# One opening stage in place of three, ahead of a hybrid decoder's first heads

**Profiler page.** The page is one execution under the profiler, slowest core; times in us unless marked ns, Lnnn a source line. Parts: engine busy times, 40 slices in busy tenths (PEclk is TensorE's granted clock), DMA queues, the critical chain, the costliest instruction groups (busy, mean ns, idle before and its releaser), DMA issues. The chain is left out here.

```text
span 4492.4 us, 58269 instructions
## 1 busy us (share of the span) xinstructions
PE 4079.9 (91%) x23602; PEld 2521.3 (56%) x23602; DVE 1704.5 (38%) x3829; ACT 945.0 (21%) x1526; POOL 146.9 (3%) x67
## 2 busy tenths in 40 slices
PE   5899989999899899799999999999999997899896
PEld 2475665857555555454565656566565655344443
DVE  2364554637321321212243333424141425444442
ACT  2232332322210110111222222222222222000111
POOL 0000000000000000000000000000000000000000
PEclk8899989999899899899999999999999998999897
DMA  4001020000614524400101010101010103889886
GB/s 107 10 6 44 6 44 5 19 26 6 184 31 164 168 53 157 117 31 2 47 19 38 19 38 19 38 22 38 22 59 0 59 19 106 278 283 305 285 293 219
DMA packets 251328, 380.32 MB, mean 85 GB/s; under 512 B 23433, under 2 KB 154318, under 8 KB 248362
## 3 DMA queue, kind: packets, MB, share of 16 engines
q1 hardware_dynamic: 190934, 186.91, 14.5%
q10 hardware_dynamic: 51408, 157.31, 10.3%
q0 software_dynamic: 8720, 32.38, 2.1%
HBM read 328.96 MB, written 114.56 MB: 99 GB/s over the span
## 5 line engine op out<-in xcount | busy, mean ns | idle before, releaser
L484 PE MATMUL ps<-xT,big 128*128 128x416 f32 x2560 | 908.9, 517 | 13.8 <-PEq L152 9.2
L1586 PE MATMUL ps<-xT,big 128*128 128x416 f32 x2560 | 902.2, 513 | 0.0
L484 PEld LDWEIGHTS ps<-xT,big 128*128 128x128 f32 x2560 | 491.0, 192 | 428.8 <-issue 424.2
L1586 PEld LDWEIGHTS ps<-xT,big 128*128 128x128 f32 x2560 | 484.8, 190 | 397.8 <-issue 397.3
L1742 DVE TENSOR_TENSOR big<-ps,rstd 128x416 f32<-128x416 f32 x160 | 94.7, 592 | 800.0 <-PE ps L1586 800.0
L2127 PE MATMUL ps<-o_words,big 128*128 128x512 f32 x512 | 288.8, 653 | 27.1 <-DVE xT L2275 14.0
L1663 PE MATMUL ps<-vtok,wt 128*128 128x128 f32 x1696 | 237.2, 280 | 24.5 <-DVE wt L1816 24.0
L1384 PE MATMUL ps<-big,wout 128*128 128x416 f32 x640 | 227.1, 517 | 18.8 <-DMA big<-scr_o 18.8
L1663 PEld LDWEIGHTS ps<-vtok,wt 128*128 128x128 f32 x1696 | 208.9, 192 | 37.8 <-DVE wt L1816 37.0
L2218 DVE STREAM_TRANSPOSE big<-rstd 128x512 f32<-128x512 f32 x312 | 207.6, 691 | 57.4 <-DMA rstd<-in_cache_fox_k 43.4
L499 DVE TENSOR_TENSOR big<-ps,rstd 128x416 f32<-128x416 f32 x100 | 59.1, 591 | 446.0 <-PE ps L484 445.9
(11 more groups left out here) (415 smaller groups left out, 4867.7 us busy)
## 6 DMA issues: line engine op xcount, KB each, us to landing
rstd<-in_cache_fox_k SPq DMA_DIRECT2D x256, 256.0 KB, 4.3
vring<-in_cache_fox_v ACTq DMA_DIRECT2D x256, 256.0 KB, 4.6
out_win_k_sample<-in_cache_win_k ACTq DMA_DIRECT2D x8, 4088.0 KB, 29.7
out_win_v_sample<-in_cache_win_v ACTq DMA_DIRECT2D x8, 4088.0 KB, 41.8
big<-in_w_in_even SPq DMA_DIRECT2D x32, 512.0 KB, 10.9
big<-in_w_in_odd SPq DMA_DIRECT2D x32, 512.0 KB, 6.8
o_words<-scr_o POOLq DMA_DIRECT2D x8, 2048.0 KB, 11.3
rstd<-in_cache_win_k SPq DMA_DIRECT2D x56, 256.0 KB, 6.1
```

The lines of the kernel that those rows point to most:

```text
L484: last = pe.matmul(k.ps[banks[at % 2]][:, 0:CH], k.w[:, j, m * P:(m + 1) * P], k.xT[:, j, n * CH:(n + 1) * CH], start=(j == 0), stop=(j == ...
L1586: last = pe.matmul(k.ps[PBANK[at % 2]][:, 0:CH], k.w[:, j, m * P:(m + 1) * P], k.xT[:, j, n * CH:(n + 1) * CH], start=(j == 0), stop=(j == ...
```

**Starting point.**

| what | us |
|---|---|
| three runs | 4490.56, 4501.35, 4495.5 |
| median | 4495.5 |
| the profiled execution | 4494.21 |
| its span in the trace | 4492.4 |
| first projection product (L484) starts | 136.03 |

**Task.**

```python
def rms_norm(x, g):
    xf = x.astype(F32)
    y = xf * lax.rsqrt(jnp.mean(xf * xf, -1, keepdims=True) + EPS)
    return y.astype(x.dtype) * g
...
    h = rms_norm(x, norm_g)
    aq, ak, av, az, ab, aa, bq, bk, bv, bg = split_cols(h @ w_in, EVEN_SPLITS)
...
    beta = jax.nn.sigmoid(ab.astype(F32))
    g = -jnp.exp(a_log.astype(F32)) * jax.nn.softplus((aa + dt_bias).astype(F32))
...
    G = jnp.cumsum(gc, axis=-1)
```

**Modification.** One stage, `opening`, stands in place of the three. SP asks for the constants, then all 17 token tiles through six slots, then the weights of head 0, then the small vectors. ACT squares each tile as it arrives, in token rows (tokens on partitions), with the sum over the 1024 features as a column of `sums`; the turned tiles go through two pairs of PSUM banks by turns. POOL's queue loads the gate weights, the gain and the two head vectors, the latter spread to all partitions. The inverse roots are made as 17 columns `rcol`; DVE builds diagonal matrices from them, and a product with ones spreads them to `k.rstd`. The gate products use 32-column weights and write four groups of 512 tokens to four groups of 32 output partitions of one bank; five transposes turn them, so that all gate work is done in columns, 128 tokens on partitions by (head, tile). A product with a triangle (`until`) gives the sums within tiles, and one more transpose the rows for `scr_g`.

```diff
-def load_tokens(nc, k, io):
...
-def token_norms(nc, k, io):
...
-def row_gates_even(nc, k, io):
...
+def opening(nc, k, io):
...
+        SLOTS = 6
+        held = lambda n: k.held.enter_context(nc.semaphore(n))
...
+        s["gw_loaded"] = held("gw_loaded")
...
+        junk, sums, rcol = sbuf("junk", [P, 2, D_MODEL]), sbuf("sums", [P, TILES + 1]), sbuf("rcol", [P, TILES + 1])
+        diag = xrow.rearrange("p a n -> p (a n)")[:, 0:(TILES + 1) * P].rearrange("p (t n) -> p t n", t=TILES + 1)
+        gw = sbuf("gw", [P, KT, 32])
+        grow, grow_s = sbuf("grow", [P, 512]), sbuf("grow_s", [32, TS])
+        logit = sbuf("logit", [P, 2 * H, TILES + 1])
+        z, soft, g = [sbuf(n, [P, H, TILES + 1]) for n in ("gz", "gsoft", "gg")]
+        by_tile, g_rows = sbuf("g_by_tile", [P, TILES + 1, H]), sbuf("g_rows", [(TILES + 1) * H, P])
+        heads, until = sbuf("head_bias", [P, 2, H]), sbuf("until", [P, P])
...
+        def load_tile(eng, t):
+
+            if t >= SLOTS:
+                eng.wait_ge(s["x_turned"], 2 * (t - SLOTS + 1))
+                eng.wait_ge(s["squared"], t - SLOTS + 1)
+            src = io.x_prompt[0, t * P:(t + 1) * P, :] if t < TILES else io.x_sample.rearrange("b l d -> (b l) d")
+            eng.dma_start(xrow[0:width(t), t % SLOTS, :], src).then_inc(x_loaded[t % SLOTS], 16)
...
         @block.sync
         def _(sp):
+            sp.dma_start(k.pack, io.c_pack).then_inc(s["const_loaded"], 16)
             for t in range(TILES + 1):
+                load_tile(sp, t)
+                if t == 4:
+                    sp.dma_start(conv_rows[0:24, :], io.state_delta_conv[0].rearrange("b r c -> (b r) c")).then_inc(s["rows_loaded"], 16)
+                    sp.dma_start(conv_rows[24:28, :], io.conv_w[0]).then_inc(s["rows_loaded"], 16)
+            load_weights(sp, k, io, ("A", 0), s["w_loaded"])
             for dst, src in vectors:
+                sp.dma_start(dst, src).then_inc(s["vec_loaded"], 16)
+            sp.wait_ge(s["rows_kept"], 1)
+            sp.dma_start(io.scr_g[:, 0:T].rearrange("h (t p) -> t h p", p=P), g_rows[0:TILES * H, :]).then_inc(s["stored"], 16)
+            sp.dma_start(io.scr_g[:, T:NT], g_rows[TILES * H:, 0:TS]).then_inc(s["stored"], 16)
+            sp.wait_ge(s["vec_loaded"], 16 * len(vectors))
+            sp.wait_ge(s["stored"], 32)
+
+        @block.gpsimd
+        def _(pool):
+            pool.memset(gw, 0.0).then_inc(s["gw_zero"], 1)
+            pool.wait_ge(s["gw_zero"], 1)
+            wv = io.w_in_even[0].rearrange("(k p) c -> p k c", p=P)
+            pool.dma_start(gw[:, :, 0:2 * H], wv[:, :, 2048:2056]).then_inc(s["gw_loaded"], 16)
+            pool.dma_start(k.g_even, io.norm_even[0].rearrange("(k p) -> p k", p=P)).then_inc(s["gw_loaded"], 16)
+            pool.dma_start(heads[:, 0, :], io.a_log[0].unsqueeze(0).broadcast_to([P, H])).then_inc(s["gw_loaded"], 16)
+            pool.dma_start(heads[:, 1, :], io.dt_bias[0].unsqueeze(0).broadcast_to([P, H])).then_inc(s["gw_loaded"], 16)
+            pool.wait_ge(s["gw_loaded"], 64)
+            scale_weights(pool, k, k.g_even, 0, s["w_loaded"], s["w_scaled"])
+            pool.wait_ge(s["w_scaled"], 1)
...
         @block.tensor
         def _(pe):
+            def turn_rows():
+                pe.wait_ge(s["rows_loaded"], 32)
+                for j in range(12):
+                    last = pe.transpose(k.ps[7][:, j * 28:(j + 1) * 28], conv_rows[:, j * P:(j + 1) * P], k.c("ident")[0:28, 0:28])
+                last.then_inc(s["rows_turned"], 1)
+
+            pe.wait_ge(s["const_loaded"], 16)
             for t in range(TILES + 1):
+                n = width(t)
                 pe.wait_ge(x_loaded[t % SLOTS], 16 * (t // SLOTS + 1))
+                for half, copied in ((0, "left_copied"), (1, "right_copied")):
+                    if t >= 2:
+                        pe.wait_ge(s[copied], t - 1)
                     for j in range(4):
                         kk = 4 * half + j
+                        last = pe.transpose(k.ps[2 * (t % 2) + half][:, j * P:j * P + n], xrow[0:n, t % SLOTS, kk * P:(kk + 1) * P],
                                             k.c("ident")[0:n, 0:n])
+                    last.then_inc(s["x_turned"], 1)
+                if t == 8:
+                    turn_rows()
+            pe.wait_ge(s["gw_scaled"], 1)
+            pe.wait_ge(s["left_copied"], TILES + 1)
+            pe.wait_ge(s["right_copied"], TILES + 1)
+            for j in range(KT):
+                for n in range(4):
+                    pe.matmul(k.ps[4][32 * n:32 * n + 32, :], gw[:, j, :], k.xT[:, j, n * 512:(n + 1) * 512], start=(j == 0), stop=(j == KT - 1))
+            for j in range(KT):
+                last = pe.matmul(k.ps[5][0:32, 0:TS], gw[:, j, :], k.xT[:, j, T:NT], start=(j == 0), stop=(j == KT - 1))
+            last.then_inc(s["gates_made"], 1)
+
+            pe.wait_ge(s["diag_made"], 1)
+            for n in range(4):
+                pe.matmul(k.ps[n], k.c("ones"), diag[:, 4 * n:4 * n + 4, :].rearrange("p t n -> p (t n)"), start=True, stop=True).then_inc(s["spread"], 1)
+            pe.wait_ge(s["rows_copied"], 1)
+            pe.matmul(k.ps[7][:, 0:TS], k.c("ones")[0:TS, :], diag[0:TS, TILES, 0:TS], start=True, stop=True).then_inc(s["spread"], 1)
+            pe.wait_ge(s["gates_kept"], 2)
+            for n in range(4):
+                last = pe.transpose(k.ps[6][:, n * P:(n + 1) * P], grow[:, n * P:(n + 1) * P], k.c("ident"))
+            pe.transpose(k.ps[5][0:TS, 0:32], grow_s, k.c("ident")[0:32, 0:32]).then_inc(s["gates_turned"], 1)
+            pe.wait_ge(s["decay"], 1)
+            pe.wait_ge(s["rstd_kept"], 5)
+            pe.matmul(k.ps[4][:, 0:TILES * H], until, g[:, :, 0:TILES].rearrange("p h t -> p t h"), start=True, stop=True)
+            pe.matmul(k.ps[5][0:TS, 64:64 + H], k.c("s_prefix")[0:TS, :], g[0:TS, :, TILES], start=True, stop=True).then_inc(s["summed"], 1)
+            pe.wait_ge(s["kept"], 1)
+            pe.transpose(k.ps[7][0:(TILES + 1) * H, 0:P], by_tile.rearrange("p t h -> p (t h)"), k.c("ident")).then_inc(s["rows_ready"], 1)
...
         @block.vector
         def _(dve):
+            d = Order(dve, s["order"])
+            dve.memset(sums, 1.0).then_inc(s["cleared"], 1)
+            dve.memset(by_tile, 0.0)
+            dve.memset(logit, 0.0)
             for t in range(TILES + 1):
+                n = width(t)
+                dve.wait_ge(s["x_turned"], 2 * t + 1)
                 dve.tensor_copy(k.xT[:, 0:4, t * P:t * P + n],
+                                k.ps[2 * (t % 2)].rearrange("p (j n) -> p j n", j=4)[:, :, 0:n]).then_inc(s["left_copied"], 1)
+                if t == 9:
+                    dve.wait_ge(s["rows_turned"], 1)
+                    dve.tensor_copy(k.conv_cols.rearrange("p a b -> p (a b)"), k.ps[7][:, 0:336]).then_inc(s["rows_copied"], 1)
+                if t == 10:
+                    dve.wait_ge(s["gw_loaded"], 64)
+                    dve.tensor_tensor(gw, gw, repeat(k.g_even, 2, 32), ALU.mult).then_inc(s["gw_scaled"], 1)
+                    dve.tensor_tensor(until, k.c("ones"), k.c("later"), ALU.subtract)
+            dve.wait_ge(s["rooted"], 1)
+            dve.wait_ge(s["x_turned"], 2 * (TILES + 1))
+            dve.tensor_tensor(diag, repeat(k.c("ident"), 1, TILES + 1), repeat(rcol, 2, P), ALU.mult).then_inc(s["diag_made"], 1)
+            dve.wait_ge(s["gates_made"], 1)
+            dve.tensor_copy(grow, k.ps[4]).then_inc(s["gates_kept"], 1)
+            dve.tensor_copy(grow_s, k.ps[5][0:32, 0:TS]).then_inc(s["gates_kept"], 1)
+            dve.wait_ge(s["gates_turned"], 1)
+            dve.tensor_tensor(logit[:, :, 0:TILES].rearrange("p r (s c) -> p r s c", c=4),
+                              k.ps[6].rearrange("p (c s r) -> p r s c", c=4, s=4)[:, 0:2 * H],
+                              repeat(rcol[:, 0:TILES].rearrange("p (s c) -> p s c", c=4), 1, 2 * H), ALU.mult)
+            d.after(dve.tensor_scalar(logit[0:TS, :, TILES], k.ps[5][0:TS, 0:2 * H], rcol[0:TS, TILES:], None, ALU.mult))
+            dve.tensor_tensor(z, logit[:, H:, :], repeat(heads[:, 1, :], 2, TILES + 1), ALU.add).then_inc(s["logits"], 1)
+            dve.wait_ge(s["spread"], 5)
+            for n in range(2):
+                dve.tensor_copy(k.rstd[:, n * 512:(n + 1) * 512], k.ps[n]).then_inc(s["rstd_kept"], 1)
+            dve.tensor_copy(k.rstd[:, T:NT], k.ps[7][:, 0:TS]).then_inc(s["rstd_kept"], 1)
+            dve.wait_ge(s["tanh_done"], 1)
+            dve.tensor_scalar(k.gate_cols[:, 0, :, :], logit[:, 0:H, :], 0.5, 0.5, ALU.mult, ALU.add)
+            dve.wait_ge(s["decay_act"], 4)
+            d.after(dve.tensor_scalar(z, z, 0.0, None, ALU.max))
+            d.after(dve.tensor_tensor(z, z, soft, ALU.add))
+            d.after(dve.tensor_tensor(g, z, repeat(heads[:, 0, :], 2, TILES + 1), ALU.mult))
+            dve.tensor_scalar(g, g, -1.0, None, ALU.mult).then_inc(s["decay"], 1)
+            dve.wait_ge(s["summed"], 1)
```

(67 more changed lines are left out.)

104 lines of the change are left out of this document (1 added, 103 removed).

**Effect.** The edit saved 1.6% of the run time.

| | median us | runs | ratio, 95% interval |
|---|---|---|---|
| before | 4494.95 | 4, from 4490.56 to 4501.35 | |
| after | 4426.3 | 4, from 4418.29 to 4427.38 | 0.9842 [0.9825, 0.9859] |

The account below looks back on a forecast made before the run. The opening was taken as a chain of waiting steps: loop to 40.7, z due at 50.0 but held by POOL to 56.1, then 8.4 us; first product taken as 64.5 instead of 136.0, saving 71.5: 4424.0 us, range 4409 to 4436.

Parts of the forecast that it names:

- a microsecond off the opening is one off the kernel: Whole kernel: the 4356 us after the opening stay as long, so 71.5 us saved there come off the total.
- The first tile: Start of the token loop: first token tile lands at some 8.4 us, the middle of bounds 7 and 9.85.
- 168 KB less is ahead of it: Start of the token loop: the reason given for a first tile at 8.4 us, earlier than 9.85.
- The fourth rival: Token loop: small-piece gate loads through POOL's queue make DVE wait at tile 10; landing at 40 us costs 11; chance 0.03.
- ACT's pace: Token loop: ACT's square, sum read and half copy need 1.92 us a tile and set the pace, ending at 40.7.
- The gate products: PE after the loop: 32 products of 512 columns in four groups of output partitions take 5.0 us.
- the spread: PE after the gate products: spreading the norms takes 4 x 0.45 and 0.3 us, to 48.5.
- 16 products of 128 columns in 0.62 us: Gate products: the earlier trace row, with four such groups, scaled by columns to get 5.0 us.
- The third rival: Gate products: four groups don't overlap; first product at 68 us (4427), or 85 (4445) at 1.2 GHz; chance 0.19.
- POOL's scaling: Head 0's weights: asked for at 29.3, scaled from 49.1 to 56.1 us, holding z, due at 50.0, until 56.1.
- The tail: From z to the first product: gate operations, store of g and stage border take 8.4 us.
- The rule weighed: PE clock: transposes don't count as activity, so gates start at 1.2 GHz, first product at 66.4; the trace spoke against it.

Follow-up runs that it names:

- late gate loads: POOL asks for its four small loads only once four tiles are turned, against the changed kernel (after): 4429.12 us.
- pieces: POOL scales head 0's weights in eight operations of 512 columns instead of one of 4096, against the changed kernel (after): 4424.01 us.
- the run with a busy PE: 14 products on a constant tile put ahead of the wait for the constants, against the changed kernel (after): 4432.09 us.

**Why the prediction was right, and where its terms were off.**

**That a microsecond off the opening is one off the kernel** held as far as the scatter lets it be seen: 70.3 us off the opening, 68.7 off the median, and POOL's later operations as much earlier. How the 70.3 us divide among the removed steps (the borders, the squares, the gate work), no run separates.

**The first tile** came at 10.63 us, not 8.4, and outside the bounds of 7 and 9.85. Over all profiles with early gate loads it came between 7.98 and 10.83, with a gap of 0.9 to 3.8 us before the second in six of these seven; in the two with late ones it came at 7.82 and 7.83, without a gap. The step that failed is "168 KB less is ahead of it": it left out POOL's four small loads, which the prediction costed only as a wait at tile 10. That wait did not exist. But from 7 to 9.5 us the engines moved 175 GB/s in after and, with the loads later, 419, both at a full DMA share:

```profile
7.00:9.50 2.50, 0.00 (x0) 0.00 (x0) 0.00 (x0) 0.00 (x0) 0.00 (x0) 1.00 1.05 175
...
37.00:39.20 2.20, 0.00 (x1) 0.00 (x0) 0.08 (x1) 2.18 (x7) 0.00 (x0) 0.96 0.94 156
39.20:42.00 2.80, 2.74 (x16) 0.89 (x20) 0.00 (x0) 2.77 (x3) 0.00 (x0) 0.50 0.86 62
42.00:45.00 3.00, 3.00 (x31) 0.82 (x27) 2.43 (x1) 0.35 (x3) 0.00 (x0) 0.93 0.91 156
```

```profile
7.00:9.50 2.50, 1.68 (x8) 1.71 (x9) 0.55 (x1) 1.73 (x2) 0.00 (x0) 1.00 1.03 419
```

(The first fence is of after, the second of late gate loads.) The fourth rival had the right cause, small pieces, in the wrong place.

**ACT's pace** was 1.52 us a tile, not 1.92. From the groups of after by line:

```profile
L362 ACT ACTIVATE junk<-xrow 128x1024 f32<-128x1024 f32 (+1 forms) x17 | 18.5, 1089 | 0.0
L364 ACT COPY xT<-ps 128x512 f32<-128x512 f32 (+1 forms) x17 | 10.0, 586 | 1.4 <-PE ps L274 1.4
L362 ACT ACTIVATION_READ_ACCUMULATOR junk<-xrow 128x1 f32 (+1 forms) x17 | 3.8, 221 | 0.0
```

The three durations are nearly those of the sum (1.09, 0.22, 0.59 against 1.15, 0.19, 0.585), but the instructions overlap by about 0.1 us each: from start to start a square takes 0.96, its read 0.09 and the copy 0.48 in the first tiles of after. A chain of instructions of one engine is summed from start to start. By luck the late first tile and the quicker pace cancelled in part, and the last half was copied at 39.1 (predicted 40.7).

**The gate products** took 8.6 us instead of 5.0, and **the spread** 3.70 for its four large products instead of 1.8. The mis-sized step is the count behind "16 products of 128 columns in 0.62 us": the trace has two records for each such f32 product (64 for the 32 of the loop above), so the 16 records of the earlier trace rows were 8 products, and the 80 "gate products" of the earlier trace rows were 40. Counted rightly, gives 9.9 us and the earlier trace rows 29 us for groups that don't overlap; the runs showed 7.05 and 27.63. The third rival was rightly rejected, with wrong prices at both ends. A further 1.6 us went to the clock, at 0.50 from 39.2 to 42 us after PE had waited 2.26 us for ACT's last copies.

**POOL's scaling** was asked for at 30.37 (29.3), began at 49.30 (49.1) and ended at 56.31 (56.1). That the start fits is luck in part: the request came 1.1 us later, and the weights took 18.9 us instead of 19.8. POOL's 7 us made the forecast robust: `z` was due at 50.0 and came at 53.53, and both lie under POOL. What PE took longer, less what the loop gave back, came out of the wait, which cost 2.8 us where z due at 50.0 would have waited 6.1. The Trainium skill, SBUF — State Buffer, section SBUF: two separate sides, says that a DVE operation with two SBUF inputs excludes a GpSimd operation that reads SBUF, and one in a 2-port mode any GpSimd operation, and that whichever starts first keeps the ports for its whole instruction. The runs agree for `z`, which has two SBUF inputs: 2.87 and 4.52 us beside one operation of 7.01, and 1.14 and 0.67 beside pieces of 1.0. The gate copy and the max have one such input and were held too (6.03 us beside the one operation, 0.53 and 0.74 beside pieces); whether that is the page's second case, no run here shows.

**The tail** from `z`'s end was 9.3 us, not 8.4: ACT's and DVE's part took 3.4 us instead of 3.2, the steps from the product with the triangle to the last copy 2.1 instead of 1.7, the store with its landing near 64.0 2.1 instead of 2.6, and the border from there to the first product 1.7 instead of 0.9.

**The rule weighed**: the chip went the trace's way. The gate products of after did begin at a granted clock of 0.50, as by the rule, but behind a wait of 2.26 us; where that wait was 0.49 to 1.54 us, they ran at 1.00 right behind the transposes (7.07 and 7.08 us). In the run with a busy PE the clock rose from 0.50 to 1.00 between 13 and 19 us, while PE did nothing but transposes.

**What to carry to other kernels.**

Where two engines meet on a resource, the step's end is set by the one that holds it, and errors upstream disappear until they outgrow the hold; so ask first what stands beside a chain, and only then sum the chain. Before scaling a row by its count, find in the code how many products its records stand for, and sum one engine's chain from start to start. Small-piece loads belong behind the first large transfers that the chain waits for: here, one wait on POOL brought the first product 1.9 to 3.2 us forward.

**What the runs showed of the hardware.**

The first two tiles of the loop took 1.94 and 1.97 us for eight transposes although the clock column reads 1.00 there; eight took 1.06 after products had kept PE busy, and 1.09 later in the loop. At a column of 0.50, in the run with a busy PE, 16 took 3.67 us, or 1.84 for eight. So the first two tiles fit a clock of 0.50 that the column does not show at the start of an execution; that is read from durations, and no row shows the clock itself there.

The gate products followed the rest before them: in the six runs where PE had waited 2.26 to 2.30 us they took 8.6 to 10.0 us, in the three where it had waited 0.49, 1.36 and 1.54 us, 7.07 or 7.08. A long wait is not the only way to the lower clock, though. In late gate loads it fell inside the loop, behind a wait of 1.08 us, and read 1.00 again from 34 us, before the gate products began at 35.92:

```profile
30.48 4.07 PE L275 MATMUL ps<-pack,xrow 128*128 128x128 f32 x24 [1.08 <-DMA xrow<-in_x_prompt]
```

```profile
29.00:33.00 4.00, 2.92 (x16) 2.68 (x15) 1.39 (x2) 3.12 (x8) 0.00 (x0) 0.65 1.03 190
```
